# Opening of a two-layer model kernel: order of the first loads, of the first norm and of the state parameters, and where a table's phases are computed

### Which function is being tuned?

```python
hn = rmsnorm(x, even_norm[i])
proj = hn @ even_w_in[i]
q, k, v, u = jnp.split(proj, [512, 640, 768], axis=-1)
...
# state space: 32 groups of 16 channels, 64 states each
dt = jnp.exp(log_dt)[:, None]
mag = jnp.exp(a_re * dt)
lam_re, lam_im = mag * jnp.cos(a_im * dt), mag * jnp.sin(a_im * dt)
den = a_re * a_re + a_im * a_im
w_re = ((lam_re - 1.0) * a_re + lam_im * a_im) / den
w_im = (lam_im * a_re - (lam_re - 1.0) * a_im) / den
bb_re = w_re[..., None] * b_re - w_im[..., None] * b_im
bb_im = w_re[..., None] * b_im + w_im[..., None] * b_re
bu_re = jnp.einsum('blgp,gnp->blgn', ug, bb_re)      # and bu_im
# h_t = lam * h_(t-1) + bu_t
y = einsum(h_re, c_re) - einsum(h_im, c_im) + d_skip * u
```

### What was edited?

The loads of the u weights and of both halves of B follow x on SyncE's queue, and eleven of the row loads, with the four of the q and k norms, come behind them. The first norm's gain, a_re, a_im and log_dt go on ScalarE's queue and have their own transpose of 56 rows; the other 76 rows have a second one, after the u projection. VectorE takes the columns and the angles first, with the columns of the normed x between them, then the root of the first norm; keeping the root's row (`keep_roots`) moves behind the state's products. ScalarE squares the second block of x after its part of the columns, and multiplies the skip d onto the diagonal later. Four passes for the phases run on GpSimd, and VectorE's three passes for them fall away. The loads of C wait only for the first piece of u weights.

```diff
@@ loads on SyncE
             for tb in range(2):
                 sp.dma_start(X[:, tb, :], a["x"][0, tb * P:(tb + 1) * P, :]).then_inc(x_loaded[tb], 16)
-            row_loads = [(ROW_NORM[0], a["even_norm"][0]), (ROW_NORM[1], a["ffn_norm"][0]),
+            group("u", w0, 768, 2)
+            for i, name in enumerate(("ssm_b_re", "ssm_b_im")):
+                sp.dma_start(braw[:, i, :].rearrange("p (j c) -> p j c", c=GROUP_CH),
+                             a[name][0].rearrange("(j g) n c -> (g n) j c", g=2)).then_inc(b_loaded, 16)
+            row_loads = [(ROW_NORM[1], a["ffn_norm"][0]),
...
             for r, v in row_loads:
                 n = v.shape[0] // P
+                r -= FIRST_ROWS
                 sp.dma_start(rows[r:r + n, :], v.rearrange("(r c) -> r c", c=P)).then_inc(rows_loaded, 16)
-            group("u", w0, 768, 2)
-            sp.dma_start(braw[:, 1, :].rearrange("p (j c) -> p j c", c=GROUP_CH),
-                         a["ssm_b_im"][0].rearrange("(j g) n c -> (g n) j c", g=2)).then_inc(b_im_loaded, 16)
+            for r, v in ((ROW_QN, a["q_norm"]), (ROW_KN, a["k_norm"])):
+                r -= FIRST_ROWS
+                for half in range(2):
+                    sp.dma_start(rows[r:r + 1, 64 * half:64 * half + 64], v).then_inc(rows_loaded, 16)
             group("kv", w0, 512, 1)
@@ GpSimd
-            for tb in range(2):
-                pool.wait_ge(x_loaded[tb], 16)
-            pool.wait_ge(rows_loaded, 16 * ROW_LOADS)
-            pool.dma_start(braw[:, 0, :].rearrange("p (j c) -> p j c", c=GROUP_CH),
-                           a["ssm_b_re"][0].rearrange("(j g) n c -> (g n) j c", g=2)).then_inc(b_loaded, 16)
+            pool.wait_ge(loaded[0], 16)
             for i, name in enumerate(("ssm_c_re", "ssm_c_im")):
                 pool.dma_start(craw[:, i], a[name][0].rearrange("(i g) c n -> (g c) i n", g=8)).then_inc(ssm_loaded, 16)
+
+            magic = 1.5 * 2.0 ** 23
+            whole = lambda v: v.rearrange("p t c -> p (t c)")
+            pool.wait_ge(consts_ready, 1)
+            pool.wait_ge(s_th, 1)
+            o.done(pool.tensor_tensor(Es, ssm[:, 22, :].unsqueeze(2).to_broadcast([P, STATE_TILES, CHUNKS]),
+                                      chunk_no.unsqueeze(1).to_broadcast([P, STATE_TILES, CHUNKS]), ALU.mult))
+            o.done(pool.tensor_scalar(whole(Ec), whole(Es), 1.0, magic, ALU.mult, ALU.add))
+            o.done(pool.tensor_scalar(whole(Ec), whole(Ec), magic, None, ALU.subtract))
+            pool.tensor_tensor(whole(Es), whole(Ec), whole(Es), ALU.subtract).then_inc(s_turns, 1)
+            pool.wait_ge(s_turns, 1)
@@ ScalarE
-            act.dma_start(log_dt, a["ssm_log_dt"][0].rearrange("(j g) -> j g", g=2)).then_inc(dt_loaded, 16)
-            for r, v in ((ROW_QN, a["q_norm"]), (ROW_KN, a["k_norm"])):
-                for half in range(2):
-                    act.dma_start(rows[r:r + 1, 64 * half:64 * half + 64], v).then_inc(rows_loaded, 16)
+            act.dma_start(log_dt, a["ssm_log_dt"][0].rearrange("(j g) -> j g", g=2)).then_inc(first_rows_loaded, 16)
+            act.dma_start(first_rows[16 + ROW_NORM[0]:24 + ROW_NORM[0], :], a["even_norm"][0].rearrange("(r c) -> r c", c=P))\
+                .then_inc(first_rows_loaded, 16)
             for r, v in ((ROW_ARE, a["ssm_a_re"]), (ROW_AIM, a["ssm_a_im"])):
-                act.dma_start(rows[r:r + 16, :], v[0].rearrange("(j g) n -> j (g n)", g=2)).then_inc(rows_loaded, 16)
+                act.dma_start(first_rows[16 + r:32 + r, :], v[0].rearrange("(j g) n -> j (g n)", g=2))\
+                    .then_inc(first_rows_loaded, 16)
...
-            norm_sq(0, X)
-            act.wait_ge(dt_loaded, 16)
+            act.wait_ge(first_rows_loaded, 16 * FIRST_ROW_LOADS)
             act.activation(dt_rows.rearrange("j (g n) -> j g n", g=2), log_dt.unsqueeze(2).to_broadcast([16, 2, STATES]),
                            ACT.Exp).then_inc(s_dt, 1)
+            norm_sq(0, X, (0,))
             act.wait_ge(cols_ready, 1)
             norm_columns(0)
+            norm_sq(0, X, (1,))
             act.wait_ge(s_th, 1)
...
-            act.wait_ge(consts_ready, 1)
-            act.wait_ge(ident_ready, 1)
-            for i in range(4):
-                act.activation(lag_w[:, i, 0, :], ident[:, :], ACT.Copy, scale=cols[:, ROW_D + i:ROW_D + i + 1])
...
             act.activation(Ec, Ec, ACT.Sin, scale=-2 * 3.1415925, bias=half_pi).then_inc(s_tab, 1)
+            act.wait_ge(consts_ready, 1)
+            act.wait_ge(ident_ready, 1)
+            act.wait_ge(cols_ready, 2)
+            for i in range(4):
+                act.activation(lag_w[:, i, 0, :], ident[:, :], ACT.Copy, scale=cols[:, ROW_D + i:ROW_D + i + 1])
@@ TensorE
             norm(0, wait=False)
-            keep_busy(7)
-            pe.wait_ge(rows_loaded, 16 * ROW_LOADS)
-            pe.transpose(ps[:, 7, 0:ROWS], rows[:, :], ident[0:ROWS, 0:ROWS])
+            pe.wait_ge(first_rows_loaded, 16 * FIRST_ROW_LOADS)
             pe.wait_ge(s_dt, 1)
-            pe.transpose(ps[:, 7, P:P + 16], dt_rows, ident[0:16, 0:16]).then_inc(cols_full, 1)
-            keep_busy(4)
-            spread_roots(0)
-            keep_busy(9)
+            pe.transpose(ps[:, 7, 0:16 + FIRST_ROWS], first_rows, ident[0:16 + FIRST_ROWS, 0:16 + FIRST_ROWS])\
+                .then_inc(cols_full, 1)
+            keep_busy(10)
             wait_all_emptied(pe, "norm0")
             feature_major("u", 1)
+            spread_roots(0)
             pe.wait_ge(s_zc, 1)
...
             feature_major("u", 1, first=1)
+            pe.wait_ge(rows_loaded, 16 * ROW_LOADS)
+            pe.transpose(ps[:, 7, P:P + ROWS - FIRST_ROWS], rows, ident[0:ROWS - FIRST_ROWS, 0:ROWS - FIRST_ROWS])\
+                .then_inc(cols_full, 1)
@@ VectorE
-            norm(0, X)
             ve.wait_ge(cols_full, 1)
-            ve.tensor_copy(cols[:, 0:ROWS], ps[:, 7, 0:ROWS]).then_inc(cols_ready, 1)
-            o.mark(ve.tensor_copy(ssm[:, 1, :], ps[:, 7, P:P + 16]))
+            ve.tensor_copy(cols[:, 0:FIRST_ROWS], ps[:, 7, 16:16 + FIRST_ROWS]).then_inc(cols_ready, 1)
+            o.mark(ve.tensor_copy(ssm[:, 1, :], ps[:, 7, 0:16]))
             ve.wait_ge(cols_ready, 1)
-            norm_columns(0)
...
             o.done(ve.tensor_scalar(K(9), K(9), magic, None, ALU.subtract))
+            norm_columns(0)
             for c in (c1, c2, c3):
                 o.done(ve.scalar_tensor_tensor(K(2), K(9), -c, K(2), ALU.mult, ALU.add))
+            o.done(ve.tensor_scalar(K(22), K(2), CHUNK / (2 * math.pi), None, ALU.mult))
...
             ve.tensor_scalar(K(6), K(6), -1.0, math.pi / 2, ALU.mult, ALU.add).then_inc(s_th, 1)
-            keep_roots(0)
+            norm(0, X)
             ve.wait_ge(consts_ready, 1)
-            o.done(ve.tensor_scalar(K(22), K(2), CHUNK / (2 * math.pi), None, ALU.mult))
-            o.done(ve.tensor_tensor(Es, K(22).unsqueeze(2).to_broadcast([P, STATE_TILES, CHUNKS]),
-                                    chunk_no.unsqueeze(1).to_broadcast([P, STATE_TILES, CHUNKS]), ALU.mult))
-            o.done(ve.tensor_scalar(whole(Ec), whole(Es), 1.0, magic, ALU.mult, ALU.add))
             ve.wait_ge(s_trig, 1)
...
+            keep_roots(0)
             keep_u(0)
-            ve.wait_ge(b_loaded, 16)
-            ve.wait_ge(b_im_loaded, 16)
+            ve.wait_ge(b_loaded, 32)
...
+            ve.wait_ge(cols_full, 2)
+            ve.tensor_copy(cols[:, FIRST_ROWS:ROWS], ps[:, 7, P:P + ROWS - FIRST_ROWS]).then_inc(cols_ready, 1)
             keep_u(1)
-            o.done(ve.scalar_tensor_tensor(whole(Es), whole(Ec), magic, whole(Es), ALU.subtract, ALU.subtract))
+            ve.wait_ge(s_turns, 1)
             ve.scalar_tensor_tensor(whole(Ec), whole(Es), -1.0, whole(Es), ALU.mult, ALU.max).then_inc(s_ph, 1)
+            ve.wait_ge(cols_ready, 2)
```

More of the change, by code:

```diff
@@ L125 @@
         TILE_WHO.append(_w)
-ROW_NORM = {0: 0, 1: 8, 2: 16, 3: 24, 4: 32, 6: 40, 7: 48, 5: 56}
-ROW_LOADS, MISC_LOADS = 18, 9
+ROW_NORM = {0: 32, 1: 40, 2: 48, 3: 56, 4: 64, 6: 72, 7: 80, 5: 88}
+FIRST_ROW_LOADS, ROW_LOADS, MISC_LOADS = 4, 15, 9
 RESIDUAL_NO = {"even_out": 0, "ffn0": 1, "odd_out": 2, "ffn1": 3, "mix_out": 4, "c_out": 5, "moe": 6}
-ROW_D, ROW_BGLU, ROW_BALPHA, ROW_QN, ROW_KN, ROW_ARE, ROW_AIM, ROW_FINAL, ROWS = 64, 68, 72, 74, 75, 76, 92, 108, 116
+ROW_ARE, ROW_AIM, FIRST_ROWS, ROW_D, ROW_BGLU, ROW_BALPHA, ROW_QN, ROW_KN, ROW_FINAL, ROWS = 0, 16, 40, 96, 100, 104, 106, 107, 108, 116
 ROW_MOE, COLS = ROWS, ROWS + KT
@@ L225, in at @@
             return v
-        rows = arena[0:ROWS, 12160:12288]
-        log_dt, dt_rows = arena[0:16, 12024:12026], arena[0:16, 12032:12160]
+        first_rows = arena[0:16 + FIRST_ROWS, 12160:12288]
+        log_dt, dt_rows = arena[0:16, 12024:12026], first_rows[0:16, :]
+        rows = spare_slab[0:ROWS - FIRST_ROWS, 0:P]
         uT = at(14848, 4, T)
@@ L337, in build @@
         rows_loaded, ssm_loaded, misc_loaded = sem("rows_loaded"), sem("ssm_loaded"), sem("misc_loaded")
```

(23 more changed lines are left out.)

### What does the profiler show before the change?

One profiled execution on the slowest core, in us unless ns is written; L12 is line 12 of the kernel. 1 busy time (PEld: TensorE's weight loads), 2 busy tenths in 40 slices (PEclk: granted clock), 3 DMA queues, 4 the chain that ended last, 5 costly groups with the idle time before them and its releaser, 6 DMA issues.

```text
span 1310.8 us, 19079 instructions
## 1 busy us (share of the span) xinstructions
PE 1145.2 (87%) x7710; PEld 867.6 (66%) x7710; DVE 692.2 (53%) x999; ACT 460.7 (35%) x588; POOL 42.9 (3%) x99
## 2 busy tenths in 40 slices
PE   8999999999999999999999999998756667566745
PEld 7868888888998888888999999953312212121211
DVE  7976777778788787776567687541101010101112
ACT  5564333335766443334455545431101010101001
POOL 5510000000000000000000000000000000000000
PEclk9999999999999999999999999999879887887878
DMA  8334555554445365556654546999999999999996
GB/s 237 145 112 130 192 193 192 192 192 161 161 129 160 122 224 185 185 184 202 190 161 129 192 162 227 414 399 409 422 421 422 421 422 422 422 422 422 421 421 252
DMA packets 140887, 343.39 MB, mean 262 GB/s; under 512 B 11922, under 2 KB 101156, under 8 KB 116756
## 3 DMA queue, kind: packets, MB, share of 16 engines
q1 hardware_dynamic: 139036, 337.83, 68.8%
q0 software_dynamic: 1536, 4.33, 1.1%
q10 hardware_dynamic: 248, 0.28, 0.1%
HBM read 341.36 MB, written 2.62 MB: 262 GB/s over the span
## 4 chain that ended last, share of the span: by engine, by line
PE 63%; DMA 23%; DVE 6%; ACT 4%; issue 2%; SPq 2%; ACTq 0%; DVEq 0%; PEldq 0%
DMA ring<-in_w_exp_up_dram 12%; PE ps L1485 11%; DMA ring<-in_w_exp_gate_dram 10%; PE ps L1387 10%; PE ps L1389 10%; PE ps L1388 10%; PE ps L1942 6%; PE ps L1487 6%; SPq L550 1%; PE ps L1299 1%; DMA ring<-in_w_exp_down_dram 1%; DVE piece_lo L2159 1%; PE ps L1254 1%; PE ps L1887 1%; PE ps L1412 1%
## 5 line engine op out<-in xcount | busy, mean ns | idle before, releaser
L2159 DVE TENSOR_TENSOR piece_lo<-ring,piece_hi 128x2048 fp32r<-128x2048 f32 x118 | 266.6, 2284 | 24.6 <-ACT piece_hi L820 24.1
L820 ACT ACTIVATE piece_hi<-ring 128x2048 fp32r<-128x2048 f32 x118 | 223.0, 1912 | 127.3 <-PE ps L1389 76.6
L1942 PE MATMUL ps<-ring,arena 128*32 128x512 f32 x992 | 157.1, 777 | 99.7 <-DMA ring<-in_w_exp_up_dram 56.0
L1485 PE MATMUL ps<-HT_both,piece_hi 128*128 128x512 f32 x640 | 223.0, 394 | 0.0
L1942 PEld LDWEIGHTS ps<-ring,arena 128*32 128x32 f32 x992 | 42.2, 137 | 207.5 <-issue 207.0
L1487 PE MATMUL ps<-HT_both,piece_lo 128*128 128x256 f32 x640 | 177.3, 277 | 0.0
L1485 PEld LDWEIGHTS ps<-HT_both,piece_hi 128*128 128x128 f32 x640 | 120.0, 187 | 27.9
L1487 PEld LDWEIGHTS ps<-HT_both,piece_lo 128*128 128x128 f32 x640 | 120.2, 188 | 0.8
L1387 PE MATMUL ps<-HT_both,piece_hi 128*128 128x256 f32 x368 | 104.8, 285 | 0.0
L1388 PE MATMUL ps<-HT_both,piece_hi 128*128 128x256 f32 x368 | 104.1, 283 | 0.0
L1389 PE MATMUL ps<-HT_both,piece_lo 128*128 128x256 f32 x368 | 104.1, 283 | 0.0
(11 more groups left out here) (488 smaller groups left out, 2001.2 us busy)
## 6 DMA issues: line engine op xcount, KB each, us to landing
ring<-in_w_exp_gate_dram SPq DMA_DIRECT2D x63, 1024.0 KB, 18.3
ring<-in_w_exp_up_dram SPq DMA_DIRECT2D x61, 1024.0 KB, 19.5
ring<-in_w_exp_down_dram SPq DMA_DIRECT2D x57, 1024.0 KB, 15.9
ring<-in_ffn_w_gate_dram SPq DMA_DIRECT2D x22, 1024.0 KB, 5.4
ring<-in_ffn_w_up_dram SPq DMA_DIRECT2D x22, 1024.0 KB, 5.4
ring<-in_ffn_w_down_dram SPq DMA_DIRECT2D x22, 1024.0 KB, 7.3
ring<-in_w_in_dram SPq DMA_DIRECT2D x20, 1024.0 KB, 5.3
ring<-in_odd_w_in_dram SPq DMA_DIRECT2D x12, 1024.0 KB, 5.2
```

The lines of the kernel that those rows point to most:

```text
L820: act.activation(piece_hi[:, h % HI_SLABS, :], ring[:, k % RING, :], ACT.Copy).then_inc(hi_made, 1)
L1485: pe.matmul(b, hi[:, kt, c], HT_both[:, :, kt * T:(kt + 1) * T], start=kt == 0, stop=False, skip_group_check=True)
L1942: ins = pe.matmul(ps[own, 2 + up, :], mGT[:, kt, own], w[e][:, k4, :], start=(kt == 0), stop=(kt == KT - 1))
L2159: ve.tensor_tensor(piece_lo[k % RING][:, :], ring[:, k % RING, :], piece_hi[:, h % HI_SLABS, :].bitcast(F32), ALU.subtract).then_inc(split, 1)
```

### How fast was the old version?

| | |
|---|---|
| median of three runs | 1314.06 us (1313.22 to 1314.46) |
| profiled execution, its own time | 1312.66 us |
| its span | 1310.8 us |
| granted TensorE clock, mean of the span | 0.943 |
| busy: TensorE, VectorE, ScalarE, GpSimd | 1145.2, 692.2, 460.7, 42.9 us |
| chain that ended last: TensorE, DMA, VectorE, ScalarE | 63%, 23%, 6%, 4% of the span |

### What was expected?

The prediction took VectorE's chain of waits to bound the first 40 us, then TensorE to 72 us. 2.1 - 0.4 = 1.7 us earlier at the chunk inputs gave 1312.4 us, range 1309.9 to 1314.8.

### Faster or slower?

The kernel now needs 0.57% more time.

The kernel became slower: 1321.02 us median (1319.98 to 1321.86) against 1314.06 (1313.0 to 1314.55) in the same session, a ratio of 1.0057 with a 95% interval of 1.0047 to 1.0067. The profiled execution took 1321.86 us, its span is 1320.1 us.

A forecast was written before the change was run, and what follows sets the result against it.

The forecast's parts named there:

- The passes leave VectorE, about 2 us: Opening: the first two rotation-table passes, 1.23 and 0.69 us, go from VectorE to GpSimd, about 2 us with gaps.
- The strongest way to the other side: GpSimd's passes take 16 us.: Opening: four GpSimd passes beside VectorE take 16 us instead of 8, copies follow 6 us late; ends at about 1317.
- With four early loads the columns come about 2 us earlier: Opening: the row transpose follows x's transposes at about 7.0 us, not 8.81; columns come 1.9 to 2.1 us earlier.
- A fall of TensorE's clock ... would cost less.: Longer gap before the u projection: a lower TensorE clock would cost less than GpSimd passes taking 16 us.
- The rest of the sum: Opening: first norm's root (about 2.3 us) moves behind the angles, not added as gain; keeping the roots costs 0.42 us.
- GpSimd's copies of u stay ahead of TensorE: Chunk inputs: GpSimd's second round of copies, which ended at 42.35 us, stays about 1 us ahead of TensorE.
- what the opening saves or loses reaches the end almost one for one: After 39.94 us: TensorE is nearly always busy to 72 us, later stages only shift, so opening savings should reach the end.

### Why was the prediction wrong?

The forecast was 1.7 us faster, and it came out 7.0 us slower. **Main cause:** the four passes over the rotation table on GpSimd stopped VectorE, which ran the chain of waits, for 5.9 us. With only these passes put back on VectorE the kernel took 1315.67 us, a ratio of 1.0017 to the kernel before instead of 1.0057; with only these passes moved in the kernel before, it took 1318.95 us (1.0051). The traces say the same: a ScalarE instruction late in the kernel, at 852.68 us before, came 6.1 us later after the change, 0.9 us later with the passes back on VectorE, and 4.2 us later with the passes alone moved.

- *"The passes leave VectorE, about 2 us": the step that failed.* The forecast put what the passes on GpSimd cost VectorE at nothing, as if GpSimd were a free second engine. They lasted 8.4 us, as forecast (8), but while one ran, small VectorE instructions of the first norm's root and of the state's products waited, mostly until it ended: one on 128x2 elements took 1.77 us instead of 0.16, one on 128x16 took 2.33 instead of 0.17. Five such waits, one of them of an SBUF copy, add up to 5.9 us.
- *"The strongest way to the other side: GpSimd's passes take 16 us."* The contention was named, but the wrong way round: the loser wasn't the engine with the long instruction but the one with the short ones, and only that one was on the chain. The profile before had hints of both ways: a VectorE pass over the table took 1.94 us beside a GpSimd copy, and 1.22 to 1.23 for others of its size; and GpSimd's copies of u took 0.29 us beside a VectorE product with one input from PSUM, but 1.17 to 1.22 us beside VectorE's two-input products of 128x1024, each ending about 0.15 us after such a product.
- *"With four early loads the columns come about 2 us earlier": mis-sized.* They came 0.8 us earlier, at 8.76 us. The a_im rows needed 5.8 us from issue to use, with 2 MB of u weights and B issued behind x in the same microseconds. With the u weights held back until the rows had landed (phases on VectorE in both), the columns came at 7.49 us, as early as forecast, and the chunk inputs 1.3 us earlier.
- *"A fall of TensorE's clock ... would cost less."* The forecast looked for it in the wrong place. The gap before the u projection was 1.6 us long, and the clock behind it was 1.00. (In the run with the passes back on VectorE the same gap was followed by a granted clock of 0.61 in the mean of the next 4.4 us, and the first half of the projection took 8.86 us instead of 7.17, off the chain; why these two differ is open.) What cost time was a gap of 4.2 us later on, opened by the state's input weights, which VectorE delivered late: after it 20 transposes ran at a granted clock of 0.50 in 4.46 us. With 34 transposes that nobody needs put into the gap they took 2.58 us, and the next product began 1.7 us earlier. With the passes back on VectorE the gap was 1.5 us and the transposes took 2.58 us, so this part too follows from the waits.
- *The rest of the sum was right.* The root fits behind the angles, keeping the roots costs 0.43 us, and GpSimd's copies of u stay ahead of TensorE. That what the opening saves or loses reaches the end almost one for one holds roughly: 6.9 us at the chunk inputs are 6.1 us at 852.68 us. The 7.0 us of the medians also hold about a microsecond from behind that row, whose cause isn't shown.

The misses account for the delay of the chunk inputs: -1.7 forecast, +5.9 for the waits, +1.3 for the late rows, +1.6 for the clock make +7.1 us, where 6.9 were measured. No run shows the gain of 1.7 us by itself. An estimate agrees with it: with the passes on VectorE and the u weights held back, the chunk inputs began 0.15 us later than before, and the two passes with their gaps took 1.9 us of VectorE's chain there (14.07 to 15.96 us), so without any passes they would begin some 1.7 us earlier.

### What carries over to other kernels?

Work moved from VectorE to GpSimd isn't free for VectorE: while a GpSimd instruction runs, a tiny VectorE instruction can wait for its whole length (0.17 us became 2.33 here), so long GpSimd passes belong beside stretches where VectorE is off the chain, and short dependent VectorE instructions beside an idle GpSimd. Such waits show in the profile as busy time; compare one line's durations, and see whether the long ones end with an instruction of the other engine. A few kilobytes that open a chain should be issued, and landed, before megabytes are put behind the first input; here that brought the chunk inputs 1.3 us forward. Where differences of a few microseconds drown in the spread of the times, the same instruction late in the trace, ahead of a stage that itself varies, tells more.

### What did the runs show of the hardware that was not expected?

- Which VectorE instruction waits depends on what GpSimd does. Beside a memset of 128x2048 (1.80 us), two-input products on 128x2 and 128x16 elements ran at 0.16 us, while a one-input tensor_scalar on 128x2 took 1.85 us and an SBUF copy of 128x256 took 1.94 us. Beside passes that read, the two-input instructions waited too.
- The wait goes either way. In the kernel before, GpSimd's copies of u of 32x128, which took 0.29 us beside a product with one input from PSUM, took 1.17 to 1.22 us beside VectorE's two-input products on 128x1024, and these kept their 1.2 to 1.3 us.
- GpSimd's tensor_scalar on 128x1024 took 1.04 us with two operations and 2.79 us with one, in two kernels alike. Beside the long one, a two-input VectorE instruction was held only for its first 1.05 us, and later ones ran at 0.16 us. Of SBUF copies, one of 128x16 that met its beginning took 1.0 us, and one of 128x256 that came 2.0 us into it was held up to its end. No run looks for the reason.
